# Moving the low-part subtraction of the gated product from VectorE to GpSimd in a SwiGLU stage, with three smaller edits of order and waits

### What does this kernel compute?

```
D_MODEL, SEQ, DEPTH, D_FF = 1024, 512, 2, 2816

def swiglu_ffn(x, wi, wo):
    gate, up = jnp.split(x @ wi, 2, axis=-1)
    return (jax.nn.silu(gate) * up) @ wo

for l in range(DEPTH):
    x = layer_norm(alpha * x + 0.5 * swiglu_ffn(x, ffn1_wi[l], ffn1_wo[l]), ln_g[l, 0], ln_b[l, 0])
    ...
    x = layer_norm(alpha * x + mix, ln_g[l, 1], ln_b[l, 1])
    x = layer_norm(alpha * x + 0.5 * swiglu_ffn(x, ffn2_wi[l], ffn2_wo[l]), ln_g[l, 2], ln_b[l, 2])
```

### What does the change do?

It touches one function, swiglu. The low parts of tiles 0 to 9 are subtracted by POOL instead of DVE, in POOL's own sequence after the lead of the stage. Before the fifth block product (q = 4), PE waits for the first combination of the tile (which follows the copy of the first product) instead of for the copy itself. In DVE's opening sequence, the second and third of the four sums for tile 5 stand behind the subtractions of tile 4's blocks 4 and 5, instead of ahead of tile 3's product. For the last tile, ACT's rounding of block 0 waits for the fourth block product (q = 3) of tile 20, where it had no wait for a block product.

```diff
--- before.py
+++ after.py
@@ -927,9 +927,7 @@
                                 pe.wait_ge(block_lo.sem, block_lo.at(-6 * S0 + q + 1) + j * 6)
                             if q == 0:
                                 pe.wait_ge(product_ready.sem, product_ready.at(-1) + j)
-                            elif q == 4:
-                                pe.wait_ge(first_copied.sem, first_copied.at(1 - S0) + j)
-                            elif q > 4:
+                            elif q >= 4:
                                 pe.wait_ge(combined.sem, combined_of(j, q - 3))
                             wh, wl = weight_block(w_hi, j, q), weight_block(w_lo, j, q)
                             out = region(u, REGIONS[q])
@@ -1046,7 +1044,7 @@
                                     act.wait_ge(block_used.sem, used_of(j, q - 4))
                                 elif q == 3:
                                     act.wait_ge(chunk_used.sem, j + (PRIME + n0))
-                                elif q > 0:
+                                else:
                                     act.wait_ge(block_used.sem, used_of(j - 1, q + 3))
                             elif q == 6:
                                 act.wait_ge(chunk_used.sem, j + (PRIME + n0))
@@ -1230,18 +1228,11 @@
                                     ins = dve.tensor_tensor(s4, raw_block(u, 3), s2, ALU.subtract)
                                 ins.then_inc(block_sums.sem, 1)
 
-                        def low_g(j, u):
-                            dve.wait_ge(rounded.sem, rounded.at(lead_tiles + 1) + j)
-                            dve.tensor_tensor(g_lo[:, j, :], prod[:, u, :], g_hi[:, j, :].bitcast(F32),
-                                               ALU.subtract).then_inc(rest_ready.sem, 1)
-
                         def body(j, u, v, early, more=True):
                             g = None if early else g_plain[:, FT + j, :]
                             for q in range(7):
                                 combine(j, u, q, g)
                                 block_low(j + 1, v, q)
-                                if q == 1 and (early or j is LATE):
-                                    low_g(j - 1, v)
                                 if q >= 3 and more:
                                     sums(j + 2, u, (q - 3,))
 
@@ -1271,23 +1262,20 @@
                         dve.wait_ge(t_raw.sem, t_raw.at(3))
                         dve.tensor_tensor(T4R, T4R, T2R, ALU.subtract).then_inc(t_raw.sem, 1)
                         sums(S0, 0, range(4))
-                        low_g(0, 0)
                         t_split(3, 1)
                         t_split(1, 2)
                         rest(1, 0)
-                        low_g(1, 1)
                         block_low(S0, 0, 0)
                         block_low(S0, 0, 1)
                         block_low(S0, 0, 2)
                         t_split(2, 3)
                         block_low(S0, 0, 3)
                         t_split(4, 5)
-                        sums(S0 + 1, 1, (0, 1, 2))
+                        sums(S0 + 1, 1, (0,))
                         rest(1, 1)
                         for q in (4, 5, 6):
                             block_low(S0, 0, q)
-                        sums(S0 + 1, 1, (3,))
-                        low_g(2, 0)
+                            sums(S0 + 1, 1, (q - 3,))
                         body(S0, 0, 1, True)
                         body(S0 + 1, 1, 0, True)
                         with dve.Fori(3, LATE // 2) as i:
@@ -1333,15 +1321,33 @@
 
                     @block.gpsimd
                     def _(pool):
+                        def low_g(j, u):
+                            pool.wait_ge(rounded.sem, rounded.at(lead_tiles + 1) + j)
+                            pool.tensor_tensor(g_lo[:, j, :], prod[:, u, :], g_hi[:, j, :].bitcast(F32),
+                                               ALU.subtract).then_inc(rest_ready.sem, 1)
+
                         def late_low(j):
                             pool.wait_ge(rounded.sem, rounded.at(lead_tiles + 1) + j)
                             pool.tensor_tensor(g_lo[:, j, :], g_plain[:, FT + j, :], g_hi[:, j, :].bitcast(F32),
                                                ALU.subtract).then_inc(rest_ready.sem, 1)
 
+                        def body(j, u, v, early):
+
+                            if early:
+                                low_g(j - 1, v)
+
                         if joined:
                             lead_pool(pool)
                         else:
                             whole_lead_pool(pool)
+                        for j in range(S0 - 1):
+                            low_g(j, j % 2)
+                        body(S0, 0, 1, True)
+                        body(S0 + 1, 1, 0, True)
+                        with pool.Fori(3, LATE // 2) as i:
+                            for u in range(2):
+                                body(i * 2 + u, u, 1 - u, True)
+                        body(LATE, 0, 1, True)
                         for j in range(LATE, FT):
                             late_low(j)
                         sums_pool(pool, acc, accq, sq, KT - 2)
```

### What does the profiler show before the change?

The page is one execution under the profiler, slowest core; times in us unless marked ns, Lnnn a source line. Parts: engine busy times, 40 slices in busy tenths (PEclk is TensorE's granted clock), DMA queues, the critical chain, the costliest instruction groups (busy, mean ns, idle before and its releaser), DMA issues. The chain is left out here.

```text
span 3600.8 us, 55748 instructions
## 1 busy us (share of the span) xinstructions
PE 3516.6 (98%) x21468; PEld 3045.0 (85%) x21468; DVE 2192.2 (61%) x3419; ACT 1556.2 (43%) x2472; POOL 476.4 (13%) x443
## 2 busy tenths in 40 slices
PE   8999999999999999989999999999999999999998
PEld 7998877998899888678998887878888878888887
DVE  6963566895489445655895445656662545556643
ACT  4542544553355343543554333445442323454432
POOL 1022103002300230032102201011111000021110
PEclk9999999999999999999999999999999999999999
DMA  3232221233322322121223333222222333132222
GB/s 141 105 127 96 89 82 66 99 105 119 115 101 106 119 99 94 67 83 48 95 104 124 111 111 120 88 97 92 95 86 97 128 108 115 64 112 94 93 92 84
DMA packets 66513, 357.45 MB, mean 99 GB/s; under 512 B 7185, under 2 KB 16929, under 8 KB 37409
## 3 DMA queue, kind: packets, MB, share of 16 engines
q1 hardware_dynamic: 62368, 342.45, 26.8%
q0 software_dynamic: 3968, 12.59, 1.1%
HBM read 341.37 MB, written 13.63 MB: 99 GB/s over the span
## 5 line engine op out<-in xcount | busy, mean ns | idle before, releaser
L394 DVE TENSOR_TENSOR w_lo<-raw,w_hi 128x2048 fp32r<-128x2048 f32 (+2 forms) x233 | 482.5, 2071 | 600.6 <-ACT w_hi L389 584.6
L389 ACT ACTIVATE w_hi<-raw 128x2048 fp32r<-128x2048 f32 (+2 forms) x224 | 373.5, 1668 | 700.3 <-PE bank L432 596.5
L430 PE MATMUL bank<-x_hi,w_hi 128*128 128x512 f32 (+1 forms) x1344 | 522.6, 389 | 2.0 <-DVE w_lo L394 2.0
L431 PE MATMUL bank<-x_lo,w_hi 128*128 128x512 f32 (+1 forms) x1344 | 510.8, 380 | 0.0
L432 PE MATMUL bank<-x_hi,w_lo 128*128 128x512 f32 (+1 forms) x1344 | 510.7, 380 | 0.0
L430 PE MATMUL banks<-x_hi,w_hi 128*128 128x512 f32 (+1 forms) x832 | 323.5, 389 | 18.2 <-POOL x_lo L628 10.9
L431 PE MATMUL banks<-x_lo,w_hi 128*128 128x512 f32 (+1 forms) x832 | 318.0, 382 | 0.0
L432 PE MATMUL banks<-x_hi,w_lo 128*128 128x512 f32 (+1 forms) x832 | 317.8, 382 | 0.0
L430 PEld LDWEIGHTS bank<-x_hi,w_hi 128*128 128x128 f32 x1344 | 253.6, 189 | 64.5 <-issue 15.4
L430 PE MATMUL bank<-f_g_hi,w_hi 128*128 128x512 f32 (+1 forms) x792 | 294.2, 371 | 3.3 <-POOL f_g_lo L1338 3.3
L432 PEld LDWEIGHTS bank<-x_hi,w_lo 128*128 128x128 f32 x1344 | 253.5, 189 | 48.1
(11 more groups left out here) (595 smaller groups left out, 8326.4 us busy)
## 6 DMA issues: line engine op xcount, KB each, us to landing
raw<-in_weights SPq DMA_DIRECT2D x217, 1024.0 KB, 4.8
raw<-in_weights SPq DMA_DIRECT2D x96, 704.0 KB, 4.0
X<-x_kept SPq DMA_DIRECT2D x5, 2048.0 KB, 9.6
x_kept<-X SPq DMA_DIRECT2D x6, 1024.0 KB, 4.7
raw<-in_weights SPq DMA_DIRECT2D x8, 768.0 KB, 4.3
odd_arena<-in_kv SPq DMA_DIRECT2D x8, 512.0 KB, 3.6
x_kept<-X SPq DMA_DIRECT2D x2, 2048.0 KB, 12.7
work<-in_rpb POOLq DMA_DIRECT2D x12, 256.0 KB, 3.0
```

The source lines that it names most:

```text
L389: act.activation(w_hi[:, s, 0:size], raw[:, s, 0:size], ACT.Copy).then_inc(hi_ready.sem, 1)
L394: dve.tensor_tensor(w_lo[:, s, 0:size], raw[:, s, 0:size], w_hi[:, s, 0:size].bitcast(F32), ALU.subtract).then_inc(lo_ready.sem, 1)
L430: pe.matmul(out, wh[:, w], hi(k), start=first and n == 0, stop=False, skip_group_check=not group)
L431: pe.matmul(out, wh[:, w], lo(k), start=False, stop=False, skip_group_check=not group)
```

### How fast was the old version?

| | |
|---|---|
| median of 3 runs | 3606.49 us (3602.56 to 3613.13) |
| the profiled execution | 3602.56 us, span 3600.8 us |
| PE busy | 3516.6 us (98% of the span) |
| PE weight loads busy | 3045.0 us (85%) |
| DVE busy | 2192.2 us (61%) |
| ACT busy | 1556.2 us (43%) |
| POOL busy | 476.4 us (13%) |
| mean granted PE clock | 0.994 of full speed |

### Did it help?

Run time went up by 0.69%.

The changed kernel takes 3631.44 us (median; 3629.67 to 3635.83) against 3606.95 us before (3602.56 to 3613.13, with one run more than the three above). The ratio is 1.0069, 95% interval 1.0054 to 1.0086: 24.5 us slower, outside the range of the prediction.

What follows compares the result with a forecast made beforehand. The prediction took PE to bound the SwiGLU stages. From 3606.5 us it added 7.6 us for PE's wait at the last tile and took off 1 us for the opening: 3613 us, range 3606 to 3621.

Steps and rivals of the forecast that it cites:

- The DVE time that the move takes away is off the path; POOL keeps up, and no reader is near.: SwiGLU stages: ten DVE subtractions per stage of about 0.69 us are off PE's path; POOL needs 1.6 us per 10 us tile.
- contention between POOL and DVE: SwiGLU tiles: POOL's subtractions slow DVE's, half a microsecond for ten tiles in four stages, 20 us; slower by over 0.3%: 0.20.
- At the last tile PE stands through a rounding, a subtraction and a combination, 1.9 us in four stages, 7.6 us.: After tile 20's fourth product: PE waits 0.61, 0.69 and 0.42 us plus hand-overs, about 1.9 us; four stages make 7.6 us.
- The 0.05 us for each hand-over: Last tile: estimated extra time per hand-over between engines, added to the 1.72 us of three instructions to give about 1.9 us.
- The new wait before the fifth product is met in the steady tiles.: Steady tiles: the combination is ready before PE's fifth product; in tile 20 the second starts at 223.10, fourth product ends about 224.54.
- The lighter, reordered opening gives back 1 us.: Opening of the stages: fewer DVE subtractions and the new order take back about 1 us in all.

### Why was the prediction wrong?

The prediction said 3613 us, 0.2% slower and within 0.3% of the time before; the kernel took 3631.44 us, 0.69% slower. Two causes of about equal size make most of the loss: the subtraction on POOL (GpSimd) holds DVE (VectorE) up in a stretch where DVE has next to no slack (11.9 us, measured with the move alone), and two new waits make PE (TensorE) stand at the last tile and lose its clock (13.2 us, measured with the two waits alone). The new order of the opening costs a few microseconds more (4.5 us, measured alone).

- **"The DVE time that the move takes away is off the path; POOL keeps up, and no reader is near." This step failed.** It is true that PE was busy 110.00 of 110 us there and that POOL had nothing to do. But DVE was busy 104.29 of those 110 us, so that it paused only about half a microsecond in each tile of 10 us. With the subtraction on POOL, one DVE subtraction per tile takes 1.79 us in place of 0.69, and ends 0.55 us after POOL's. Started 0.60 us apart behind one another, DVE's instructions save 0.60 us by the one that left and lose 1.1 us by the one that is held, 0.50 us net. The pauses did not take that up: in the tile looked at they were 0.19 and 0.30 us before and 0.20 and 0.19 us after. What stayed stands ahead of sums that wait, by the kernel's code, for the subtraction just ahead of them on DVE itself. So only 0.10 us was free, and 0.40 us reached PE, whose fifth product waits for a combination behind the held subtraction. The tile period goes from 10.04 to 10.44 us: 0.4 us in each of six tiles in four stages, 9.6 us; with the move alone the kernel took 3618.80 us against 3606.89. That the instruction on POOL does it, and not the waits or the readers, is shown by the kernel before with one subtraction a tile added on POOL whose result nobody reads: 3630.19 us. The Trainium skill, page "SBUF — State Buffer", section "SBUF: two separate sides", says that VectorE with two SBUF inputs and a GpSimd instruction that reads SBUF take a shared pair of ports under an exclusive lock, and that the loser fully blocks. The trace agrees in both directions: DVE held until POOL's end, and one POOL subtraction of 5.69 us that ended 1.15 us after DVE fell idle.
- **The right mechanism was named as a rival and given too small a chance.** The prediction gave contention between POOL and DVE, half a microsecond for each of ten tiles in four stages, as the strongest way to a slower end and left slower by over 0.3% at 0.20. The mechanism was real. Its price was too high: 20 us against 11.9 us measured with the move alone, a net 0.4 us in six tiles. That the rival's total, 3633 us, comes within 2 us of the measured 3631.44 us is luck, since what it had too much here made up for the clock and the opening, which it left out.
- **"At the last tile PE stands through a rounding, a subtraction and a combination, 1.9 us in four stages, 7.6 us." The mechanism and the gap were right, the term was too small.** PE stood 1.93 us in the trace, 7.7 us in four stages with the two waits alone. The 0.05 us for each hand-over was a guess; the trace has 0.2 us for all of them together. Behind such a gap the granted clock fell from 2.4 to 1.2 GHz for about 3.4 us, so that each stage of that kernel's profile was 3.7 us longer; it took 3619.35 against 3606.17 us, 13.2 us. The gaps make 7.7 us of this; the rest fits the lower clock, which was read in the profiled execution only. The Trainium skill, page "TensorE: Matmul & The Clock Gate", section "What's actually happening", gives these two levels and ties them to how busy the engine was; the trace agrees on the levels: with the two waits alone, 0.50 of full speed from 1.3 to 2.8 us behind the first gap, and 1.00 before it and later. With ACT's wait alone the gap was 1.1 us, the clock did not fall, and the kernel took 3609.84 us against 3606.89, no clear difference. So the gap of 1.93 us takes ACT's late rounding together with a fifth product that waits for a combination that DVE makes behind that block's subtraction. The wait of PE alone was not run.
- **"The new wait before the fifth product is met in the steady tiles." This holds only without the move.** With both waits and no move, tiles 5 to 10 kept their period of 10.0 us. In the changed kernel it is the very wait at which PE stood in each of these tiles, because the held subtraction delays the combination. The wait adds nothing to that loss: with the move alone PE stood before the sixth product instead, and the period was the same 10.44 us.
- **"The lighter, reordered opening gives back 1 us." The sign was wrong.** Two of the sums for tile 5 had been made while DVE waited for ACT's silu of tile 3. Behind tile 4's subtractions, they stand in front of its first combination, and DVE idles in their old place: with the new order alone its idle time before the product of tile 3 went from 0.79 to 2.12 us, PE stood 1.19 us at tile 4 in each stage, and the kernel took 3610.65 us against 3606.17, 4.5 us.

The parts add up as far as they were measured together: the move alone 11.9 us, all but the move 12.1 us, in sum 24.0 of the 24.5 us. The intervals of the two are about 5 us to either side, so the close sum is partly luck. Within the second part, the two waits alone (13.2 us) and the order alone (4.5 us) make 17.7 us, more than the 12.1 us of both together; the intervals are too wide to say whether that difference is real. In the profile of the two waits the clock fell behind all four gaps; in that of all but the move it fell behind two of four gaps of the same 1.93 us. What decides whether it falls was not found out.

### What carries over to other kernels?

Before moving an elementwise instruction to an engine that looks free, look at the engine it leaves: where that one is busy 95% of the time, the question is not what it saves (0.60 us here) but whether the two engines can run at once (1.1 us lost here), and a trace shows that by instructions of one shape with two durations. Of the pauses that the busy engine has left, count only those that the added time can fill (0.10 of 0.49 us here). Follow a new wait through the program order of every engine that it stops, as an ACT wait reached PE through DVE's queue, and count the clock that PE loses behind a gap of about 2 us as well as the gap. Work that stands in an engine's idle time is free only there: moving it behind the critical work cost more than the order looked to give.

### What did the runs show of the hardware?

- A DVE subtraction of two SBUF tensors (128x512, fp32) takes 0.69 us, and 1.79 us when it starts 0.37 us after a POOL subtraction of the same size. In the 24 steady tiles of the changed kernel it ended 0.53 to 0.56 us after POOL's instruction. The POOL instruction took 1.30 us while DVE was idle, mostly 1.5 to 1.8 us in the steady tiles, and 5.69 us beside a DVE that ran without a pause.
- Behind gaps of PE of 1.93 us at tile 20, in a stretch that is otherwise fully busy, the clock fell to half for about 3.4 us: in four stages of four with the two waits alone, three of four in the changed kernel and two of four with all but the move. Behind the gaps at tile 4 it fell once in the changed kernel (1.95 us) and twice with the unread subtraction (2.2 us, where a third such gap had no fall). Behind gaps of 1.1 to 1.6 us it did not: four each with ACT's wait alone, with all but the move and with the new order alone, and three at tile 4 of the changed kernel.
